# Gate products of two merge columns placed among the steps of the passes; merge with two gate sets

**Trace summary.** How to read it: one execution, slowest core, us unless ns; L and a number is a source line. 1 busy time by engine, 2 the same in 40 slices (tenths; PEclk the granted TensorE clock), 3 DMA queues, 4 the chain that set the end, 5 groups by cost and what they waited for, 6 DMA issues and landing times.

```text
span 2115.5 us, 60812 instructions; the slowest of 8 cores (2096.9 to 2115.5 us)
## 1 busy us (share of the span) xinstructions
PE 1745.7 (83%) x22959; PEld 937.3 (44%) x22959; DVE 1210.4 (57%) x2516; ACT 1059.7 (50%) x1978; POOL 168.9 (8%) x213
## 2 busy tenths in 40 slices
PE   2686778788788888888787888888776999999998
PEld 1353445445444544444444444444432444444443
DVE  2365776577667668767676858586753212212243
ACT  3677667866675665555556565565452011111122
POOL 1000000000000001011010102020102111100000
PEclk9797999899899999999999999999787999999999
DMA  9213110311021120403122122213023565644343
GB/s 199 70 32 101 32 20 15 94 33 18 17 44 30 22 42 12 72 12 60 24 42 42 32 42 42 42 16 68 12 41 60 99 102 95 100 85 72 96 148 114
DMA packets 65860, 121.49 MB, mean 57 GB/s; under 512 B 39973, under 2 KB 40206, under 8 KB 62302
## 3 DMA queue, kind: packets, MB, share of 16 engines
q0 software_dynamic: 24512, 72.91, 21.1%
q1 hardware_dynamic: 41070, 44.70, 7.0%
HBM read 177.10 MB, written 13.47 MB: 90 GB/s over the span
## 4 chain that ended last, share of the span: by engine, by line
PE 50%; DVE 17%; ACT 16%; issue 14%; DMA 3%; DVEq 1%; ACTq 0%; POOL 0%; SPq 0%; POOLq 0%
PE pb L937 14%; PE pb L1140 11%; PE pb L1173 6%; PE pb L1151 5%; ACT L1397 2%; PE pb L1018 2%; DMA s_ARENA<-xprev 2%; PE pb L874 1%; DVE s_ARENA L1746 1%; PE pb L867 1%; PE pb L998 1%; DVE s_ARENA L1774 1%; ACT s_ARENA L1203 1%; PE pb L1037 1%; DVE s_ARENA L1636 1%
## 5 line engine op out<-in xcount | busy, mean ns | idle before, releaser
L937 PE MATMUL pb<-s_hTB,s_WB 128*128 128x512 bf16 x1536 | 411.5, 400 | 1.1 <-issue 0.9
L1140 PE MATMUL pb<-s_hTB,s_WB 128*128 128x512 bf16 x1024 | 227.5, 380 | 5.7 <-DVEq L1487 5.7
L937 PE MATMUL pb<-s_HA,s_WB 128*128 128x512 bf16 x768 | 210.3, 405 | 2.1 <-DVE s_shc L1542 1.9
L1802 DVE TENSOR_TENSOR s_ARENA<-pb,s_ARENA 128x512 f32<-128x512 f32 (+1 forms) x96 | 48.3, 517 | 274.7 <-PE pb L1151 274.7
L1424 ACT ACTIVATE s_ARENA<-pb 128x512 f32<-128x512 f32 (+1 forms) x96 | 40.6, 458 | 304.1 <-PE pb L1140 304.1
L937 PEld LDWEIGHTS pb<-s_hTB,s_WB 128*128 128x128 bf16 x1536 | 128.9, 101 | 138.5 <-issue 22.6
L1636 DVE CAST s_ARENA<-pb 128x512 bf16<-128x512 f32 x160 | 109.8, 686 | 122.3 <-PE pb L1037 121.6
L673 POOL DMA_DIRECT2D s_WB<-w_in x106 | 56.7, 536 | 1425.3 <-PE pb L867 796.7
L1140 PEld LDWEIGHTS pb<-s_hTB,s_WB 128*128 128x128 bf16 x1024 | 99.1, 98 | 120.6 <-issue 7.7
L1299 ACT CAST s_ARENA<-pb 128x512 bf16<-128x512 f32 x192 | 110.1, 583 | 76.9 <-PE pb L1019 76.4
L1018 PE MATMUL pb<-s_ARENA 64*64 64x128 bf16 x1536 | 107.7, 235 | 43.2 <-ACT s_ARENA L1299 13.8
(11 more groups left out here) (253 smaller groups left out, 3525.4 us busy)
## 6 DMA issues: line engine op xcount, KB each, us to landing
s_WB<-w_in POOLq DMA_DIRECT2D x106, 512.0 KB, 5.1
s_ARENA<-xprev SPq DMA_DIRECT2D x8, 1024.0 KB, 11.3
s_ARENA<-xown SPq DMA_DIRECT2D x8, 1024.0 KB, 5.3
s_hTB<-xown SPq DMA_DIRECT2D x8, 1024.0 KB, 5.3
yp<-s_hTB SPq DMA_DIRECT2D x16, 512.0 KB, 3.4
s_ARENA<-wout POOLq DMA_DIRECT2D x11, 512.0 KB, 6.0
s_ARENA<-swkv SPq DMA_DIRECT2D x8, 512.0 KB, 4.4
o_wkvs<-s_ARENA SPq DMA_DIRECT2D x8, 512.0 KB, 7.2
```

What stands on the lines that cost most here:

```text
L937: i = pe.matmul(ps(key)[:, 0:PT], lhsT=wt[:, kc, :], rhs=HT[p // 2][:, kc, cols(p)], start=(kc == 0), stop=(kc == 15))
L1140: i = pe.matmul(ps(st, h)[:, 0:PT], lhsT=wt[:, kc, :], rhs=hTB[:, kc, cols(h)], start=(kc == 0), stop=(kc == 15))
```

**Timings so far.**

- median of 3 runs: 2116.09 us
- profiled execution: its own time: 2116.85 us
- its span (slowest core; all cores 2096.9 to 2115.5): 2115.5 us
- TensorE busy: 1745.7 us (83%)
- VectorE busy: 1210.4 us (57%)
- ScalarE busy: 1059.7 us (50%)
- GpSimd busy: 168.9 us (8%)
- L1140, gate products, 128x512: 227.5 us in 1024 matmuls
- L1151, branch products, 128x512: 115.6 us in 512 matmuls

**Computes.**

```python
h = rmsnorm(x, norm_g); z = h @ w_in                   # (.., 2048) @ (2048, 10368)
o_r = rwkv7(z[..., :4224]) ; o_g = rg_lru(z[..., 4224:6272])   # two branches, 1024 wide each
y_r = o_r @ w_out_rwkv ; y_g = o_g @ w_out_lru         # (.., 1024) @ (1024, 2048)
m_r, m_g = z[..., 6272:8320], z[..., 8320:]            # gates, from h alone
merged = sigmoid(m_r) * y_r + sigmoid(m_g) * y_g
out = x + merged @ w_out ; y = rmsnorm(out, final_norm_g)
```

**Change tried.** Four gate blocks (`j` 0 and 1, both gates) become steps `ez` of the planner's list, in quarters of four matmuls, with a place from 31 to 33 in its ranking (the last unit is number 31). Their sigmoids go into tiles carved over the last unit's element tiles and wait for its step `b2` (and two others). `GT` gets a second set, `j % 2`. The merge's order becomes gate block of `j + 2`, both branch products of `j`, second gate block of `j + 2`. The sample products of gates and of branches get one bank each. Ten blocks of `w_out` are held in the ARENA instead of 11, and one staging tile moves to `LW`.

```diff
-RINGS = {..., "mz": [0, 1, 2], "my": [4, 5, 6], "ms": [3, 7]}
+RINGS = {..., "mz": [0, 1, 2], "my": [4, 5, 6], "mzs": [3], "mys": [7]}
-NWO = 11
+NWO = 10
+EARLY = 2
+LANES = {"ez": (31.0, 33.0), ...
+    before = ("b2", 3, 7)
+    for st in gate_steps():
+        key = st[:4]
+        done = [(key + (3,) if len(st) == 5 else st, "A")]
+        banks = [] if st[-1] and len(st) == 5 else [("z" if len(st) == 5 else "m", 1, 1, done)]
+        op(st, "P", 1.6 if len(st) == 5 else 0.9, (before, "P"), (("xts", 3), "D"), banks=banks)
+        if done[0][0] == st:
+            op(st, "A", 0.5 if len(st) == 5 else 0.2, (st, "P"), (("b2", 3, 7), "D"), (("b2", 3, 7), "A"), (("bos", 3, 7), "D"))
+        before = st
+def gate_steps():
+    return [("ez", j, i) + x for j in range(EARLY) for i in range(2)
+            for x in [(h, q) for h in range(2) for q in range(4)] + [(2,)]]
@@ planned()
+    gates, (first, last) = gate_steps(), LANES["ez"]
+    rows += [(first + (last - first) * i / len(gates), st) for i, st in enumerate(gates)]
     plan.add("fence")
     for j in range(16):
-        for st in (("mz", j, 0), ("mz", j, 1), ("my", j, 0), ("my", j, 1)):
-            plan.add(*st)
+        if j + EARLY < 16:
+            plan.add("mz", j + EARLY, 0)
+        plan.add("my", j, 0)
+        plan.add("my", j, 1)
+        if j + EARLY < 16:
+            plan.add("mz", j + EARLY, 1)
         if j:
             plan.add("ot", j - 1)
@@ tiles of the merge
     at[0] = 0
+    WOUT = [carve(D * 2, BF16) for _ in range(6)]
+    assert at[0] == end
+    GT = [[[carve(PT * 4) for _ in range(2)] + [carve(NS * 4)] for _ in range(2)] for _ in range(EARLY)]
+    assert at[0] <= elem
     MT = carve(16 * (2 * PT + NS) * 2, BF16).rearrange("p (j c) -> p j c", j=16)
     WOB = [[blocks(2048, 8, 128) for _ in range(2)] for _ in range(2)]
-    GT = [[carve(PT * 4) for _ in range(2)] + [carve(NS * 4)] for _ in range(2)]
-    STG = [carve(PT * 4) for _ in range(2)]
+    STG = [carve(PT * 4), LW[:].bitcast(F32)[:, 0:PT]]
-    WOUT = [carve(D * 2, BF16) for _ in range(NWO)]
+    WOUT += [carve(D * 2, BF16) for _ in range(NWO - 6)]
@@ TensorE
+            elif k == "ez":
+                key = st[:4]
+                wt = ready(st[:3]) if st[3:] == (0, 0) else wslot(plan.block[st[:3]])
+                if st[3] == 2:
+                    samples(key, 0, wt, hTB)
+                else:
+                    h, q = st[3:]
+                    if q == 0:
+                        pe.wait_ge(*room(key))
+                    for kc in range(4 * q, 4 * q + 4):
+                        i = pe.matmul(ps(key)[:, 0:PT], lhsT=wt[:, kc, :], rhs=hTB[:, kc, cols(h)], start=(kc == 0),
+                                      stop=(kc == 15))
+                    if q == 3:
+                        i.then_inc(fill(key), 1)
@@ ScalarE
+            elif k == "ez":
+                j, i2, h = st[1:4]
+                key = st[:4]
+                if j == 0 and i2 == 0 and h == 0:
+                    act.wait_ge(s("b2d"), 32)
+                    act.wait_ge(s("smp"), 8)
+                    act.wait_ge(s("vb"), 16)
+                    for i in range(2):
+                        act.wait_ge(*emptied(("bos", 3, 7), i))
+                act.wait_ge(*filled(key))
+                act.activation(out=GT[j][i2][h], in_=ps(key)[:, 0:PT if h < 2 else NS], func=AF.Sigmoid).then_inc(empty(key), 1)
             elif k == "mz":
-                    if j:
-                        act.wait_ge(s("mt"), 3 * (j - 1) + h + 1)
-                    act.activation(out=GT[i2][h], in_=ps(st, h)[:, 0:w], func=AF.Sigmoid).then_inc(empty(st, h), 1)
+                    act.wait_ge(s("mt"), 3 * (j - EARLY) + h + 1)
+                    act.activation(out=GT[j % EARLY][i2][h], in_=ps(st, h)[:, 0:w], func=AF.Sigmoid).then_inc(empty(st, h), 1)
```

More of the change, by code:

```diff
@@ L29 @@
 SAMP = [False, False, False, True]
-RINGS = {"z": [0, 1], "m": [3, 4], "p": [2, 5, 6], "c": [7], "mz": [0, 1, 2], "my": [4, 5, 6], "ms": [3, 7]}
+RINGS = {"z": [0, 1], "m": [3, 4], "p": [2, 5, 6], "c": [7], "mz": [0, 1, 2], "my": [4, 5, 6], "mzs": [3], "mys": [7]}
 NW = 6
-NWO = 11
+NWO = 10
+EARLY = 2
 TILES = [8, 0, 1, 2, 3, 4, 5, 6, 7]
@@ L80, in weights @@
             self.use((k, p // 2), 24, st)
+        elif k == "ez":
+            self.use(st[:3], 49 + st[2] * 16 + st[1], st[:3] + (2,))
     def add(self, *st):
@@ L87, in add @@
             self.take(st, k, 2)
-            self.take(st, "ms")
+            self.take(st, k + "s")
             if k == "mz":
@@ L91, in add @@
         elif k == "ot":
-            self.take(st, "ms")
+            self.take(st, "mys")
         elif k == "fo":
@@ L104 @@
           "sb": 3}
-LANES = {"xs": (1.0, 13.0), "z0": (-2.0, -1.64), "lora0": (-1.61, -1.561), "kk0": (-1.501, -1.154), "cl0": (-1.354, -1.305), "kkr0": (-1.305, -1.256), "av0": (-1.256, -1.158), "ex0": (-1.158, -1.06), "a0": (-1.0, -0.7), "t0": (-0.7, -0.288), "t40": (-0.288, -0.205), "t50": (-0.205, -0.164), "ta0": (-0.164, -0.081), "pp0": (-0.081, -0.04), "h0": (-0.2, 0.94), "lz0": (-0.23, 0.0), "lc0": (0.34, 0.39), "la0": (0.53, 0.585), "lh0": (0.585, 0.64), "z1": (-2.0, -1.67), "lora1": (-1.55, -1.512), "kk1": (-1.512, -1.399), "cl1": (-1.399, -1.362), "kkr1": (-1.362, -1.324), "av1": (-1.324, -1.248), "bo1": (-1.248, -1.105), "ex1": (-1.135, -1.06), "a1": (-1.03, -0.663), "t1": (-0.663, -0.297), "t41": (-0.297, -0.223), "t51": (-0.223, -0.187), "ta1": (-0.187, -0.113), "pp1": (-0.113, -0.077), "rt1": (-0.077, -0.04), "h1": (-0.2, 0.745), "y1": (0.745, 0.94), "sb1": (1.21, 1.535), "pm1": (1.535, 1.596), "rg1": (1.596, 1.758), "pv1": (1.758, 1.819), "pn1": (1.839, 1.88), "lg1": (0.6, 0.87), "lz1": (-0.23, 0.0), "lc1": (0.34, 0.45), "la1": (0.53, 0.585), "lh1": (0.585, 0.64), "lb0": (0.17, 0.17), "lb1": (0.17, 0.17)}
+LANES = {"ez": (31.0, 33.0), "xs": (1.0, 13.0), "z0": (-2.0, -1.64), "lora0": (-1.61, -1.561), "kk0": (-1.501, -1.154), "cl0": (-1.354, -1.305), "kkr0": (-1.305, -1.256), "av0": (-1.256, -1.158), "ex0": (-1.158, -1.06), "a0": (-1.0, -0.7), "t0": (-0.7, -0.288), "t40": (-0.288, -0.205), "t50": (-0.205, -0.164), "ta0": (-0.164, -0.081), "pp0": (-0.081, -0.04), "h0": (-0.2, 0.94), "lz0": (-0.23, 0.0), "lc0": (0.34, 0.39), "la0": (0.53, 0.585), "lh0": (0.585, 0.64), "z1": (-2.0, -1.67), "lora1": (-1.55, -1.512), "kk1": (-1.512, -1.399), "cl1": (-1.399, -1.362), "kkr1": (-1.362, -1.324), "av1": (-1.324, -1.248), "bo1": (-1.248, -1.105), "ex1": (-1.135, -1.06), "a1": (-1.03, -0.663), "t1": (-0.663, -0.297), "t41": (-0.297, -0.223), "t51": (-0.223, -0.187), "ta1": (-0.187, -0.113), "pp1": (-0.113, -0.077), "rt1": (-0.077, -0.04), "h1": (-0.2, 0.745), "y1": (0.745, 0.94), "sb1": (1.21, 1.535), "pm1": (1.535, 1.596), "rg1": (1.596, 1.758), "pv1": (1.758, 1.819), "pn1": (1.839, 1.88), "lg1": (0.6, 0.87), "lz1": (-0.23, 0.0), "lc1": (0.34, 0.45), "la1": (0.53, 0.585), "lh1": (0.585, 0.64), "lb0": (0.17, 0.17), "lb1": (0.17, 0.17)}
 def lane(steps, name, n):
@@ L399, in planned @@
             if taken:
-                key = st[:-1] if st[0] in COLUMN else ("g",) + st[1:3] if st[0] == "h" else st
+                key = st[:-1] if st[0] in COLUMN else ("g",) + st[1:3] if st[0] == "h" else st[:4] if st[0] == "ez" else st
                 if len(taken) == 2 and st[0] == "lgate":
@@ L557, in build @@
     RKV = [Rt, Kt, Vt]
+    elem = at[0]
     EPt = carve(NCH * 65 * 4).rearrange("p (c l) -> p c l", l=65)
@@ L883, in program_pe @@
             k = st[0]
-            p = st[1] if len(st) > 1 and k not in ("mz", "my", "ot", "fo", "st") else 0
+            p = st[1] if len(st) > 1 and k not in ("ez", "mz", "my", "ot", "fo", "st") else 0
             full = FULL[p]
-            n = nu(p, st[2]) if len(st) > 2 and k not in ("mz", "my") else 0
+            n = nu(p, st[2]) if len(st) > 2 and k not in ("ez", "mz", "my") else 0
             u = n % 2
@@ L1800, in program_dve @@
                     dve.wait_ge(*filled(st, h))
-                    dve.wait_ge(*emptied(("mz", j, i2), h))
-                    dve.tensor_tensor(out=GT[i2][h], in0=ps(st, h)[:, 0:w], in1=GT[i2][h], op=ALU.mult).then_inc(
+                    dve.wait_ge(*(emptied(("ez", j, i2, h)) if j < EARLY else emptied(("mz", j, i2), h)))
+                    g = GT[j % EARLY]
+                    dve.tensor_tensor(out=g[i2][h], in0=ps(st, h)[:, 0:w], in1=g[i2][h], op=ALU.mult).then_inc(
                         empty(st, h), 1)
@@ L1806, in program_dve @@
                         dve.wait_ge(*emptied(st, h))
-                        dve.tensor_tensor(out=MT[:, j, c], in0=GT[0][h], in1=GT[1][h], op=ALU.add).then_inc(s("mt"), 1)
+                        dve.tensor_tensor(out=MT[:, j, c], in0=g[0][h], in1=g[1][h], op=ALU.add).then_inc(s("mt"), 1)
             elif k == "ot":
```

**Outcome.** Change in run time: -0.95%.

The change takes 2093.85 us (median of 4 runs, 2092.68 to 2096.32) against 2114.38 us before (4 runs): a ratio of 0.9905, 95% interval 0.9884 to 0.9926. Run once more beside the experiments it gave 0.9920 (0.9900 to 0.9939). Ratios here leave out runs in which the cores of one die ran at a lower granted clock and took some per cent longer.

The account below looks back on a forecast made before the run. TensorE was taken to bound the merge, and the last unit's passes the time before it. Terms 29.2 + 1 - 6 + 2 - 3 gave 23 us faster, so 2093 us, range 2085 to 2109 us.

Parts of the forecast that it names:

- The merge loses 29.2 us, and its first block starts warm, 1 us more: In the merge: four gate blocks at 7.3 us each leave saturated TensorE, 29.2 us; a warm first block gains 1 us.
- The sample products' single bank is waited for at columns 14 and 15, 3 us: End of the merge: with no gate block between columns 14 and 15, waiting for the single sample-product bank costs 3 us.
- 6 us for quarters between short links and table switches, less 2 us for the warmer clock: Last unit's passes: gate quarters in the chain and sigmoid table switches cost 6 us; faster chain products return 2 us.
- TensorE as mostly waiting ahead of the fence: Last unit's passes: TensorE mostly waits, busy 31.4 of 46 us, then 15.0 of 36 us; 35.6 us idle between 1540 and 1622.
- The way to the other side that was named: Passes: late sigmoids hold gate quarters' banks, stalling state and sample chains at each link; over 30 us later, 2120 us; slower: 0.08.

**Why the prediction was right in the sum, and which term was off.**

The forecast was 23 us faster, 2093 us. Measured were 20.5 us between the medians (2114.38 to 2093.85) and, with the change run again in a second set, a ratio of 0.992, which is 17 us. The main cause is the one that was forecast: four gate blocks left the merge, a stretch in which TensorE is saturated, and were done in idle TensorE time of the passes ahead of it. With the merge's new order alone, and the four blocks left behind the fence, the kernel took 1.003 of the time of before (0.999 to 1.006) and its merge 364.3 us; with the blocks moved the merge takes 333.4 us. So the move is worth 30.9 us in the merge, and the order nothing.

The passes run as 32 units, and each ends in an output step on VectorE; units 30 and 31 are the last two. Term by term, in means over the cores:

- "The merge loses 29.2 us, and its first block starts warm, 1 us more": 30.9 us measured for both. The warm start by itself gave nothing. Six of eight cores (four when the change was run again) start the merge at full speed, with 7.3 us for the first block in place of 8.7 to 10.3 before, but the merge is 333.4 us on all eight: on the warm six the clock falls near the end of the merge, behind a wait of 2.08 us. What is over 29.2 us fits the clock of the whole merge: with the change 8 of its wide products on each core take about 0.63 us in place of 0.38, with the order alone 15 in the mean.
- "The sample products' single bank is waited for at columns 14 and 15, 3 us": right in size; with the order alone the merge is 3.5 us longer. TensorE waits 3.8 us at the two state outputs behind those columns, and no longer 1.7 us at the first output product; on five of the eight cores the clock also falls behind the first of these waits.
- "6 us for quarters between short links and table switches, less 2 us for the warmer clock": this is the term that was mis-sized. The last stretch of the passes, from the output step of unit 30 to that of unit 31, grew from 30.3 to 38.8 us: 8.5 us, not 4. The 2 us came out: from the last unit's first state product on TensorE to the end the stretch takes 27.7 us in place of 29.5. The 6 us were 10.3: that product starts 11.1 us behind the output step of unit 30, and 0.8 us before the change.

Together, 30.9 - 3.5 - 8.5 = 18.9 us, which is what the mean of the cores gained (18.8 us).

The two prices that the term named explain little of it: with the same quarters and table loads in another order, most of the late start was gone (below). Table switches did not grow in number: in the 90 us ahead of the merge ScalarE loads a table 8 times with the change and 9 times before, on all eight cores, since the new sigmoids fall next to sigmoids that were there. But one load of 1.28 us now stands in the way of the first state product. Each load takes 1.28 us, as the Trainium skill states too (page "ScalarE: Activation LUTs", section "What ACT_TABLE_LOAD costs"); the drain of about 1380 ns that it adds is not seen, as here an activation follows 1.30 us behind the start of the load. And the stretch ahead of the last one, between the output steps of units 29 and 30, is only 0.2 us longer, with nine gate quarters of four matmuls each among its links (32.6 to 32.8 us; before, one VectorE step in it is drawn out by 1.5 us beside a GpSimd step, so the quarters cost about 1.7 us there, net of what the clock gave back). The forecast also read TensorE as mostly waiting ahead of the fence; that holds for the last 36 us (15.0 us busy), and not for the 46 us before them (31.4 us busy).

What the runs show in place of the 6 us is a late start, and fixed orders hold it. In TensorE's order the first state product stands behind the second half of a gate block, which waits for a PSUM bank. In GpSimd's order the diagonal that feeds the product stands behind a weight load, and this load waits for the same gate block to be done with its weights. The planner that wrote the orders gives no time to GpSimd's loads. With only the load moved back the stretch was 36.4 us, where the change run beside it took 39.0; with the state products moved up in TensorE's order as well it was 34.2 us, with the same work, and the kernel took 0.988 of the time of before. These two orders thus account for 4.6 of the 8.5 us (38.8 less 34.2). The bank is freed by a sigmoid of the last projection on ScalarE and VectorE's product with it. Since the change, that sigmoid stands behind a copy that waits for unit 30's output step, and behind the table load; before, it was done ahead of that copy. Neither run changed this third order, so its share is not shown.

Of the other 3.9 us, 2.1 are a start that is still 2.9 us behind the output step, as one more load stands ahead of the first diagonal and TensorE waits 1.6 us for that diagonal; the other 1.8 us lie between that product and the end (31.3 us in place of 29.5), where a VectorE step takes 2.4 us in place of 0.71. This remainder was read from the traces and not isolated by a run.

The way to the other side that was named, a gate quarter that waits for a bank whose sigmoid comes late on ScalarE and stalls the state chain, did happen. It happened at one link, not at each, and the five state steps behind it ran faster than before: a pair of state products took 0.61 us in place of 1.02, at a granted clock of 0.96 in place of 0.66 in the last 36 us of the passes. So it cost 8.5 us and not 30.

That the profiled slowest core gained 24.0 us and the mean core 18.8 is spread among the cores: before, the slowest core reached unit 30's output at 1591.0 us, 11.5 us behind the mean; after, at 1583.6 us, 3.6 us behind it.

**What to carry to other kernels.**

Work that depends on nothing late can leave a saturated stage for idle time in a stage that waits, and it is worth its full price there: the merge got 30.9 us shorter by four blocks that take 29.2 us at full clock. What it costs is read from the first link of the critical chain behind the place where it goes in, on every engine whose order is fixed, the queue that issues loads included: ask what each new item waits for, and what stands behind it. A planner that leaves out one queue can put a critical step behind a wait that it cannot see.

**What the runs showed of the hardware.**

VectorE and GpSimd held each other up. The VectorE product that writes the recurrent branch's output (528 elements in each partition) takes 0.71 us with the change, where GpSimd is idle, and 2.35 to 2.45 us with the state products first, where a GpSimd diagonal of 1.90 us runs beside it. Before the change the addition in the output step of unit 30 took 2.20 us next to a diagonal, and 0.69 us after, where the diagonal came later. The Trainium skill states that a VectorE instruction with two inputs in SBUF contends with a GpSimd instruction that reads SBUF, through a pair of ports that the two engines share under an exclusive lock (page "SBUF — State Buffer", section "Who interferes with whom"). The traces agree: both VectorE steps read two inputs in SBUF, and the one of 2.45 us ends at 1587.47 us, 0.56 us behind the end of the diagonal. Here, moving a GpSimd step earlier lengthened VectorE's chain.

TensorE's clock did not fall behind every equal wait. Behind the 2.08 us wait near the end of the merge, six cores ran 8 wide products at about 0.63 us; the two cores that had run as many at the start of the merge ran none there. Each core paid once, and no run shows why.
